# Position-major projections of a two-block transformer kernel: strips of 512 columns in two slabs of half the rows, in place of slabs of 256 columns

## The chip, the cores and the metric

One core of a Trainium2 chip. The metric is device time in microseconds of one execution. TensorE does the matmuls, VectorE (DVE), ScalarE (ACT) and GpSimd (POOL) the rest; SyncE issues the loads.

## The reference, cut to what matters

Two blocks run one after the other on 256 positions with 1024 features, in float32. What the change touches are the projections whose results are wanted with positions on the partitions:

```python
# first block
h = rmsnorm(x, norm1_g); u = h @ w_in                    # 1024 -> 7168
x_rnn, g_rnn, q, k, v, g_br = split(u)                   # q, k, v: 3 x 1024 columns
ya = rg_lru(causal_dwconv(x_rnn), ...) * gelu(g_rnn)     # scan over positions
q, k = rmsnorm per head of 128; yb = causal attention(q, k, v), 8 heads
x = x + (sigmoid(g0) * (ya @ w_proj_rnn) + sigmoid(g1) * (yb @ w_proj_attn)) @ w_out
x = x + (gelu(dwconv(h2 @ w_up)) * (h2 @ w_gate)) @ w_down
# second block
proj = rmsnorm_2(x) @ w_in_2                             # 1024 -> 3488
qa, ka, va, q_lat, kv_lat, k_r, g_a, g_b = split(proj)   # the first 1440 columns up to g_a
# rotary positions on qa, ka; sliding window attention with sinks
# norms of q_lat (384) and kv_lat (256), w_uq, w_ukv, a second attention, gates, w_out, an FFN
```

## The kernel before

Weights come through a ring of RING = 3 slots of 128x2048 float32 (1 MB), in the order of PLAN. A slab of kind "cols" is 256 columns (WIDE) of all 1024 rows, laid out as 8 row tiles k of 128x256. SyncE's `load(s)` waits for lo_ready of slab s-3 and issues two DMAs of 512 KB. ScalarE's `pre(s)` (L428) makes whi, a rounded copy, once the slab has landed and TensorE has finished slab s-3; VectorE's `pre(s)` (L795) makes wlo = raw - whi. TensorE waits for wlo and then multiplies three times per tile (`three`, L1288 to L1290: hi x hi, the low part of one, the low part of the other), 48 matmuls of 256 columns per slab.

A slab that is wanted with features on the partitions has the weights stationary (`feature_tiles`). The position-major ones, slabs S_Q to S_GATE-1 (9 to 20: q, k and v) and S2_SEQ to S2_GA-1 (six slabs, 1440 columns, the last 160 wide), have the activations stationary and the weights moving (`positions`): for each of 8 row tiles, two halves of 128 positions, each into one half of the bank ps[g % 2], where g counts the groups. So successive slabs alternate between ps0 and ps1, and a slab waits (`bank_ready`) until the group before last has been copied out. After each slab ScalarE copies two pieces of 128x256 out (`evac_qkv`, L568; in the second block L698), scaled by a column.

Order of the work around them, as written out for each engine:
- ScalarE, slabs 9 to 16: pre(s+3), the evacuation, four squares with sums per slab (L588, for the norms of the heads), then for slabs 9 to 11 the decays of two chunks (L559, L560), from slab 12 on the square root of one recurrent chunk (L577). Slabs 17 to 20: pre(s+3), a wait for chunk 4 + s - S_V (v overwrites the tile of the decays), evacuation, root.
- VectorE, slabs 9 to 20: pre(s+3), and from slab 12 on one recurrent chunk (L941 to L945, with the scan L944); at slab 17 also the scaling of k (L958).
- GpSimd: for each chunk the split into high and low part (L1206, L1208). The first attention's copies on ScalarE (L464, L465) stand behind a wait for the last of these, ya_lo.
- TensorE: attention step 0 (transposes into PST = ps2, L1362) ahead of slab S_GATE = 21, step 1, which needs ScalarE's copy of them, ahead of slab 22.
- Second block: the matmuls for the sums of squares (`sums`, L1330, L1332) stand inside slab S2_SEQ+1 ahead of k = 6 and wait for GpSimd's fold (L1193, L1195). ScalarE takes the roots of them before its first evacuation. GpSimd rotates qa behind the evacuations of slabs 0 and 1 of this stretch, ka behind that of slab 2 (L1237 to L1242, `rotate`). TensorE's step 100, ahead of slab S2_GA+1, waits for rope_q, the end of these rotations; step 101 in the middle of that slab needs ScalarE's copy of its transposes (L467). ScalarE, behind the last evacuation, computes and applies the norms of the latents (L703 to L713), then the tanh of a gate (L768), then that copy.

Banks ps2 to ps7 belong to attention, sums and the FFN's down projection; PST is ps2, the scores are in ps3 and ps7, the transposed probabilities in ps4 and ps6, the outputs in ps5.

Of the kernel before, what the change touches and what calls it, by code (L numbers as in the profile page):

```python
# [16 lines left out]
P = 128  # L17
# [3 lines left out]
KD = D // P  # L21
# [24 lines left out]
def slab_plan():  # L46
# [3 lines left out]
    plan += [("w_in", "cols", WIDE * i) for i in range(8, 28)]  # L50
# [3 lines left out]
    plan += [("w_in_2", "cols", WIDE * i) for i in range(6)]  # L54
# [18 lines left out]
S2_OSWA, S2_OMLA, S2_OUT = FFN1 + 50, FFN1 + 52, FFN1 + 54  # L73

# [84 lines left out]
def program(nc, t):  # L159
    f32, f32r = mybir.dt.float32, mybir.dt.float32r  # L160
    ALU, ACT, AX = mybir.AluOpType, mybir.ActivationFunctionType, mybir.AxisListType.X
    with ExitStack() as ctx:
# [93 lines left out]
        ps = [ctx.enter_context(nc.psum_tensor(f"ps{i}", [P, 512], f32)) for i in range(8)]  # L256
        PST, PSS, PSPT, PSPV, PSA, PSB = ps[2], (ps[3], ps[7]), (ps[4], ps[6]), ps[5], ps[6], ps[7]
# [70 lines left out]
        def _(sp_eng):  # L328
# [7 lines left out]
            def load(s):  # L336
# [11 lines left out]
                if kind == "cols":  # L348
# [65 lines left out]
        def _(e):  # L414
# [148 lines left out]
            def evac_qkv(s, dst, i):  # L563

                g = GROUP_OF[(s, 0)]
                e.wait_ge(group_done, g + 1)
                for h in range(HALVES):
                    ins = e.activation(dst[:, h, WIDE * i:WIDE * i + WIDE], ps[g % 2][:, 256 * h:256 * h + 256],  # L568
                                       ACT.Copy, scale=rstd_sq[:, h:h + 1])
                free_bank(ins)  # L570
                e.wait_ge(bank_free["act"], emptied(g)[1])
# [9 lines left out]
            for s in range(S_Q, S_V):  # L581
# [3 lines left out]
                evac_qkv(s, dst, i)  # L585
                for h in range(HALVES):
                    for hd in (2 * i, 2 * i + 1):
# [10 lines left out]
            for s in range(S_V, S_GATE):  # L598
                pre(s + 3)
                e.wait_ge(ya_ready, 4 + s - S_V + 1)  # L600
                evac_qkv(s, v_s, s - S_V)
# [86 lines left out]
            for s in range(S2_SEQ, S2_GA):  # L688
# [4 lines left out]
                g = GROUP_OF[(s, 0)]  # L693
                i = s - S2_SEQ
                width = min(WIDE, SEQ_COLS - WIDE * i)
                e.wait_ge(group_done, g + 1)
                for h in range(HALVES):
                    ins = e.activation(u2[:, h, WIDE * i:WIDE * i + width], ps[g % 2][:, 256 * h:256 * h + width],  # L698
                                       ACT.Copy, scale=rstd_sq[:, h:h + 1])
                free_bank(ins)  # L700
# [485 lines left out]
        def _(e):  # L1186
# [63 lines left out]
            for a in range(2):  # L1250
                e.wait_ge(bank_free["act"], U2_FREE[a])
# [5 lines left out]
            e.wait_ge(bank_free["act"], U2_FREE[2])  # L1257
# [27 lines left out]
        def _(e):  # L1285
# [6 lines left out]
            def bank_ready(g):  # L1292

                if g >= 2:
                    who, n = emptied(g - 2)
                    e.wait_ge(bank_free[who], n)
# [26 lines left out]

            def sums(n, seq):
# [9 lines left out]
            def att(step):  # L1334
                kind_base = 0 if step < 100 else 100
                u = unit_of(step)
                if u is not None and not (8 <= u < 16 and u % 2):
# [4 lines left out]
                    if u == 0:  # L1342
                        e.wait_ge(qk_scaled, 1)
                    if u == 8:
# [317 lines left out]
```

## Time and profile before

| | us |
|---|---|
| median of 3 runs | 858.81 (857.94 to 859.26) |
| span of the profiled execution | 857.9 |
| TensorE busy | 826.2 |
| VectorE busy | 562.5 |
| ScalarE busy | 449.7 |
| GpSimd busy | 109.3 |

The busy time of TensorE is that of pipelined matmuls, whose ends overlap: the distance from start to start is what one of them takes. A row of a timeline gives the start in us from the start of the span, the duration, the engine, the line of the kernel, what is written from what, and in brackets the idle time before it with its releaser.

### The profile page before, as it was taken

What the parts mean: (1) busy time and instruction counts of PE and PEld (TensorE: products, weight loads), DVE (VectorE), ACT (ScalarE), POOL (GpSimd) and SP (SyncE); (2) the same over time, 40 slices, a digit from 0 to 9 for tenths busy, and PEclk for the clock granted to TensorE, in tenths of its full rate; (3) what the DMA queues carried; (4) which work ended last, traced back from release to release, by engine and by line L of the source; (5) the groups of instructions that cost most, each with busy time, mean ns of one, the idle gap of its engine ahead of it and who ended that gap; (6) DMA issues with size and microseconds to landing.
All of it is one profiled execution on the core that took longest, in us unless ns stands there. A gap on an engine that the chain in (4) does not pass through costs nothing.

```text
span 857.9 us, 15943 instructions
## 1 busy us (share of the span) xinstructions
PE 826.2 (96%) x6412; PEld 799.8 (93%) x6412; DVE 562.5 (66%) x711; ACT 449.7 (52%) x645; POOL 109.3 (13%) x118
## 2 busy tenths in 40 slices
PE   4999999999999999999999999999999999999996
PEld 4999999999999999999999998889899999999994
DVE  4795499476567777766777645777777555555553
ACT  4668984556435444334435656766555443444333
POOL 2130055000021000000000691400012000000000
PEclk9999999999999999999999999999999999999998
DMA  9987988666879788888888693674469798888841
GB/s 224 214 196 157 198 188 176 131 142 131 182 172 184 149 186 182 171 191 188 178 176 173 136 211 80 139 154 99 112 139 192 153 198 189 192 181 184 180 95 49
DMA packets 121857, 140.90 MB, mean 164 GB/s; under 512 B 5459, under 2 KB 112979, under 8 KB 121812
## 3 DMA queue, kind: packets, MB, share of 16 engines
q1 hardware_dynamic: 121668, 140.17, 77.1%
q8 instruction: 32, 0.52, 0.3%
q14 instruction: 13, 0.11, 0.1%
q10 hardware_dynamic: 144, 0.10, 0.0%
HBM read 139.20 MB, written 1.05 MB: 163 GB/s over the span
## 4 chain that ended last, share of the span: by engine, by line
PE 76%; ACT 9%; DVE 8%; issue 2%; DMA 2%; POOL 1%; SPq 1%; DVEq 0%; ACTq 0%; POOLq 0%
PE ps L1288 24%; PE ps L1290 24%; PE ps L1289 24%; ACT whi L428 3%; DVE wlo L795 3%; DMA raw<-in_w_in 2%; POOL vv L1193 1%; ACT pT L588 1%; PE ps L1397 1%; SPq L334 1%; PE ps L1383 1%; PE ps L1373 1%; ACT gate L560 1%; PE ps L1362 0%; ACT pr L491 0%
## 5 line engine op out<-in xcount | busy, mean ns | idle before, releaser
L1288 PE MATMUL ps<-ahi,whi 128*128 128x256 f32 x1600 | 458.9, 287 | 15.3 <-DVE alo L810 12.8
L1289 PE MATMUL ps<-alo,whi 128*128 128x256 f32 x1600 | 454.1, 284 | 0.0
L1290 PE MATMUL ps<-ahi,wlo 128*128 128x256 f32 x1600 | 454.1, 284 | 0.0
L795 DVE TENSOR_TENSOR wlo<-raw,whi 128x2048 fp32r<-128x2048 f32 x131 | 301.5, 2303 | 202.3 <-ACT whi L428 202.0
L428 ACT ACTIVATE whi<-raw 128x2048 fp32r<-128x2048 f32 x131 | 250.3, 1911 | 211.0 <-PE ps L1290 200.8
L1288 PEld LDWEIGHTS ps<-ahi,whi 128*128 128x128 f32 x1600 | 308.6, 193 | 17.7 <-DVE wlo L871 12.8
L1289 PEld LDWEIGHTS ps<-alo,whi 128*128 128x128 f32 x1600 | 308.6, 193 | 0.6
L1290 PEld LDWEIGHTS ps<-ahi,wlo 128*128 128x128 f32 x1600 | 308.4, 193 | 0.0
L1288 PE MATMUL ps<-whi,ahi 128*128 128x256 f32 (+3 forms) x396 | 124.5, 314 | 0.9 <-ACT qk L568 0.4
L1290 PE MATMUL ps<-whi,alo 128*128 128x256 f32 (+3 forms) x396 | 123.4, 312 | 0.0
L1289 PE MATMUL ps<-wlo,ahi 128*128 128x256 f32 (+3 forms) x396 | 123.3, 311 | 0.0
L1288 PEld LDWEIGHTS ps<-whi,ahi 128*128 128x128 f32 x396 | 75.8, 191 | 6.4 <-issue 2.2
L1290 PEld LDWEIGHTS ps<-whi,alo 128*128 128x128 f32 x396 | 75.8, 191 | 4.0
L1289 PEld LDWEIGHTS ps<-wlo,ahi 128*128 128x128 f32 x396 | 75.9, 192 | 3.4
L1193 POOL TENSOR_TENSOR vv<-vv 128x512 f32<-128x512 f32 x12 | 22.2, 1847 | 259.2 <-ACT vv L445 258.6
L655 ACT ACTIVATE qk<-qk 128x512 f32<-128x512 f32 x22 | 13.9, 632 | 43.8 <-DVE qk L1070 32.9
L1216 POOL TENSOR_TENSOR alo<-gate,ahi 128x512 fp32r<-128x512 f32 x4 | 8.7, 2180 | 162.8 <-ACT ahi L613 162.8
L1206 POOL CAST ahi<-pr 128x256 fp32r<-128x256 f32 x8 | 17.1, 2135 | 67.7 <-DVE pr L945 67.7
L1074 DVE TENSOR_TENSOR qk<-qk 128x512 f32<-128x512 f32 x22 | 15.2, 692 | 9.0 <-ACT qk L655 7.8
L810 DVE SCALAR_TENSOR_TENSOR alo<-x_res,params,ahi 128x256 fp32r<-128x256 f32 x32 | 18.9, 640 | 1.4 <-ACT ahi L441 1.3
L441 ACT ACTIVATE ahi<-x_res,params 128x256 fp32r<-128x256 f32 x32 | 14.1, 496 | 9.0 <-DVE x_res L992 7.2
L474 ACT ACTIVATE pT<-ps 128x384 f32<-128x384 f32 x24 | 11.6, 484 | 13.4 <-PE ps L1383 13.3
(188 smaller groups left out, 654.9 us busy)
## 6 DMA issues: line engine op xcount, KB each, us to landing
raw<-in_w_in SPq DMA_DIRECT2D x84, 512.0 KB, 6.7
raw<-in_w_up SPq DMA_DIRECT2D x44, 512.0 KB, 6.4
raw<-in_w_gate SPq DMA_DIRECT2D x44, 512.0 KB, 6.5
raw<-in_w_down SPq DMA_DIRECT2D x44, 512.0 KB, 6.0
raw<-in_w_out SPq DMA_DIRECT2D x16, 512.0 KB, 6.2
raw<-in_w_proj_rnn SPq DMA_DIRECT2D x8, 512.0 KB, 5.7
raw<-in_w_proj_attn SPq DMA_DIRECT2D x8, 512.0 KB, 5.8
raw<-in_w_o_swa SPq DMA_DIRECT2D x4, 512.0 KB, 6.3
```

The lines of the kernel that those rows point to most:

```text
L428: e.activation(whi[slot][:, :], raw[slot][:, :], ACT.Copy).then_inc(hi_ready, 1)
L441: e.activation(h_dst[:, c, :], X[:, c, :], ACT.Copy, scale=gains[:, c:c + 1]).then_inc(h_hi, 1)
L474: e.activation(pT[:, u % 2, :], PSPT[u % 2][:, 0:3 * P], ACT.Copy).then_inc(aPTe, 1)
L655: e.activation(buf, buf, func).then_inc(f_glu, 1)
L795: e.tensor_tensor(wlo[slot][:, :], raw[slot][:, :], whi[slot][:, :].bitcast(f32), ALU.subtract).then_inc(lo_ready, 1)
L810: e.scalar_tensor_tensor(lo_dst[:, c, :], X[:, c, :], gains[:, c:c + 1], hi_src[:, c, :].bitcast(f32), ALU.mult, ALU.subtract).then_inc(h_ ...
L1074: e.tensor_tensor(actf, cv, gt, ALU.mult).then_inc(f_act, 1)
L1193: e.tensor_tensor(SQ[:, 0:2, :], SQ[:, 0:2, :], SQ[:, 2 * i:2 * i + 2, :], ALU.add).then_inc(folded, 1)
L1206: e.tensor_copy(pairs[1][0][:, m, :], ya).then_inc(ya_hi, 1)
L1288: e.matmul(out, lhs[0], rhs[0], start=first, stop=False, skip_group_check=True)
L1289: e.matmul(out, lhs[0], rhs[1], start=False, stop=False, skip_group_check=True)
L1290: return e.matmul(out, lhs[1], rhs[0], start=False, stop=last, skip_group_check=True)
```

## The change

A position-major slab is now a "strip" half: 512 columns of half of the rows (4 row tiles of 128x512, again 1 MB). Two slabs after one another, first rows 0 to 511 and then 512 to 1023, make a strip. Each of the two halves of positions has a bank of its own; strips go to (ps2, ps3) and (ps4, ps5) in turn. A slab is 24 matmuls of 512 columns. The last strip of the second block is 416 columns wide in both of its slabs, in place of 256 and 160. ScalarE evacuates a strip after its second slab with two instructions of 512 (or 416) columns, and takes the eight squares of its four heads then. A third or later strip waits for the evacuation of the strip before last. GpSimd's rotations of qa wait for strip 0, those of ka for strip 1 (slab 3 of the stretch). The attention steps 0 and 100 wait also for the evacuation of the last strip that used ps2. The sums stand in the same slab, ahead of its third row tile.

```diff
-    plan += [("w_in", "cols", WIDE * i) for i in range(8, 28)]
+    plan += [("w_in", "strip", (2 * WIDE * (4 + i // 2), i % 2)) for i in range(12)]
+    plan += [("w_in", "cols", WIDE * i) for i in range(20, 28)]
...
-    plan += [("w_in_2", "cols", WIDE * i) for i in range(6)]
+    plan += [("w_in_2", "strip", (2 * WIDE * (i // 2), i % 2)) for i in range(6)]
...
+        def strip_banks(strip):
+            return (ps[2], ps[3]) if strip % 2 == 0 else (ps[4], ps[5])
...
+                if kind == "strip":
+                    col, half = arg
+                    width = strip_width(s)
+                    view = r[:, 0:4 * width].rearrange("p (k n) -> p k n", k=4)
+                    src = w.rearrange("(b k a p) n -> b a p k n", b=2, a=2, p=64)[half]
+                    halves(slot, lambda a: src[a][:, :, col:col + width], view)
...
-            def evac_qkv(s, dst, i):
+            def evac_strip(s, dst, col):
 
                 g = GROUP_OF[(s, 0)]
+                width = strip_width(s)
                 e.wait_ge(group_done, g + 1)
-                for h in range(HALVES):
-                    ins = e.activation(dst[:, h, WIDE * i:WIDE * i + WIDE], ps[g % 2][:, 256 * h:256 * h + 256],
-                                       ACT.Copy, scale=rstd_sq[:, h:h + 1])
-                free_bank(ins)
+                for h, bank in enumerate(strip_banks(strip_of(s))):
+                    free_bank(e.activation(dst[:, h, col:col + width], bank[:, 0:width], ACT.Copy,
+                                           scale=rstd_sq[:, h:h + 1]))
                 e.wait_ge(bank_free["act"], emptied(g)[1])
...
-                evac_qkv(s, dst, i)
+                if i % 2:
+                    evac_strip(s, dst, 256 * (i - 1))
                 for h in range(HALVES):
-                    for hd in (2 * i, 2 * i + 1):
+                    for hd in range(2 * i - 2, 2 * i + 2) if i % 2 else ():
...
-                evac_qkv(s, v_s, s - S_V)
+                if (s - S_V) % 2:
+                    evac_strip(s, v_s, 256 * (s - S_V - 1))
...
+                if (s - S2_SEQ) % 2:
+                    evac_strip(s, u2, WIDE * (s - S2_SEQ - 1))
...
-                e.wait_ge(bank_free["act"], U2_FREE[a])
+                e.wait_ge(bank_free["act"], U2_FREE[1])
...
-            e.wait_ge(bank_free["act"], U2_FREE[2])
+            e.wait_ge(bank_free["act"], U2_FREE[3])
...
-                if g >= 2:
+                if GROUPS[g][0] in (S_GATE, S_GATE + 1):
+                    e.wait_ge(bank_free["act"], emptied(GROUP_OF[(S_RI, 6 + GROUPS[g][0] - S_GATE)])[1])
+                elif GROUPS[g][0] in (S2_GA, S2_GA + 1):
+                    e.wait_ge(bank_free["dve"], emptied(GROUP_OF[(FFN1, 2 * STEPS - 2 + GROUPS[g][0] - S2_GA)])[1])
+                elif g >= 2:
...
+            def strips(s, act, ready):
+
+                strip, half = strip_of(s), PLAN[s][2][1]
+                width = strip_width(s)
+                if half == 0 and strip >= 2:
+                    e.wait_ge(bank_free["act"], emptied(GROUP_OF[(s - 3, 0)])[1])
+                for k in range(4):
+                    ready(4 * half + k)
+                    for h, out in enumerate(strip_banks(strip)):
+                        ins = three(out[:, 0:width], tuple(a[:, 4 * half + k, P * h:P * h + P] for a in act),
+                                    weights(s % RING, k, slice(0, width), width), k == 0 and half == 0,
+                                    k == 3 and half == 1)
+                ins.then_inc(group_done, 1)
...
                     if u == 0:
                         e.wait_ge(qk_scaled, 1)
+                        e.wait_ge(bank_free["act"], emptied(GROUP_OF[(S_GATE - 3, 0)])[1])
                     if u == 8:
                         e.wait_ge(rope_q, 1)
+                        e.wait_ge(bank_free["act"], emptied(GROUP_OF[(S2_GA - 1, 0)])[1])
...
+                if kind == "strip":
+                    strips(s, act, lambda k: (hook() if hook and k % 4 == 2 else None, ready(k)))
+                    return
```

## Rows read from the trace of the kernel before

**Rows 1.** The page: busy time of the engines, and the ending chain by engine.
```profile
PE 826.2 (96%) x6412; PEld 799.8 (93%) x6412; DVE 562.5 (66%) x711; ACT 449.7 (52%) x645; POOL 109.3 (13%) x118
...
PE 76%; ACT 9%; DVE 8%; issue 2%; DMA 2%; POOL 1%; SPq 1%; DVEq 0%; ACTq 0%; POOLq 0%
```

**Rows 2.** Timeline of TensorE, slabs 10 to 12: start us, us, instruction.
```profile
78.00 0.28 PE L1288 MATMUL ps<-whi,ahi 128*128 128x256 f32 x1
...
95.28 0.28 PE L1288 MATMUL ps<-whi,ahi 128*128 128x256 f32 x1
```

**Rows 3.** The chain that ended last, 147 to 152 us: start us, us, what.
```profile
147.43 2.40 POOL ahi L1206
149.91 0.74 POOL alo L1208
...
151.70 0.93 PE ps L1362 x4
```

**Rows 4.** Groups of VectorE by line, 105 to 148 us: busy, mean ns, idle before.
```profile
L795 DVE TENSOR_TENSOR wlo<-raw,whi 128x2048 fp32r<-128x2048 f32 x8 | 18.3, 2283 | 0.0
...
L941 DVE SCALAR_TENSOR_TENSOR gate<-gate,xa 128x256 f32<-128x256 f32 x8 | 4.4, 544 | 2.1 <-ACT sm L577 2.0
```

**Rows 5.** Timeline of VectorE, the first recurrent chunk.
```profile
105.46 0.43 DVE L941 SCALAR_TENSOR_TENSOR gate<-gate,xa 128x256 f32<-128x256 f32 x1 [1.95 <-ACT sm L577]
```

**Rows 6.** Groups of ScalarE by line, 75 to 105 us.
```profile
L568 ACT ACTIVATE qk<-ps,rstd_sq 128x256 f32<-128x256 f32 x8 | 3.2, 455 | 0.0
```

**Rows 7.** Busy time by window: TensorE, weight load, VectorE, ScalarE, GpSimd, granted clock, DMA.
```profile
149.50:151.70 2.20, 0.01 (x2) 0.04 (x1) 0.91 (x4) 0.88 (x3) 1.05 (x2) 1.00 0.85 156
151.70:155.30 3.60, 3.60 (x16) 3.41 (x17) 1.28 (x4) 3.59 (x5) 0.00 (x0) 0.53 1.12 243
```

**Rows 8.** Timeline of TensorE at the sums of the second block.
```profile
484.28 0.61 PE L1330 MATMUL ps<-ones,vv 128*128 128x1 f32 x4 [1.24 <-POOL vv L1195]
```

**Rows 9.** Timeline of TensorE, the 512 column matmuls of the last loop.
```profile
683.85 0.40 PE L1288 MATMUL ps<-whi,ahi 128*128 128x512 f32 x1
...
689.32 0.28 PE L1288 MATMUL ps<-ahi,whi 128*128 128x256 f32 x1
```

**Rows 10.** Timeline of TensorE, the 160 column slab, its first and the one after its last.
```profile
504.30 0.24 PE L1288 MATMUL ps<-whi,ahi 128*128 128x160 f32 x1
...
509.63 0.32 PE L1288 MATMUL ps<-ahi,whi 128*128 128x256 f32 x1
```

**Rows 11.** Timeline of ScalarE: evacuations, 256 columns twice, and a 512 column copy.
```profile
81.97 0.81 ACT L568 ACTIVATE qk<-ps,rstd_sq 128x256 f32<-128x256 f32 x2
82.81 0.31 ACT L588 ACTIVATE pT<-qk 128x128 f32<-128x128 f32 x1
...
519.58 0.58 ACT L467 ACTIVATE qkT<-ps 128x512 f32<-128x512 f32 x1
```

**Rows 12.** Timeline of GpSimd, the rotations of q and k.
```profile
486.96 0.46 POOL L1237 TENSOR_TENSOR gate<-qk,ropeA 128x128 f32<-128x128 f32 x1 [2.73 <-ACT qk L698]
...
503.56 0.47 POOL L1237 TENSOR_TENSOR gate<-qk,ropeA 128x128 f32<-128x128 f32 x1
...
506.43 0.32 POOL L1237 TENSOR_TENSOR gate<-qk,ropeA 128x64 f32<-128x64 f32 x1
...
512.15 2.46 POOL L1242 TENSOR_TENSOR vv<-gate 128x64 f32<-128x64 f32 x1
```

**Rows 13.** Groups of VectorE by line, 487 to 515 us.
```profile
L795 DVE TENSOR_TENSOR wlo<-raw,whi 128x2048 fp32r<-128x2048 f32 x6 | 14.4, 2405 | 12.2 <-ACT whi L428 12.2
```

**Rows 14.** Timeline of TensorE, first transposes and first scores of the second attention.
```profile
515.43 0.60 PE L1362 MATMUL ps<-ident,vv 128*128 128x128 f32 x4
...
520.21 0.48 PE L1372 MATMUL ps<-qkT 64*128 64x128 f32 x2 [1.32 <-ACT qkT L467]
```

**Rows 15.** The chain that ended last, 512 to 520 us.
```profile
512.10 0.57 ACT qk L698 x2
...
519.67 0.48 ACT qkT L467
```

More of the change, by code:

```diff
@@ L73, with strip_width, strip_of @@
 S2_OSWA, S2_OMLA, S2_OUT = FFN1 + 50, FFN1 + 52, FFN1 + 54
+def strip_width(s):
+    return SEQ_COLS - 4 * WIDE if S2_GA - 2 <= s < S2_GA else 2 * WIDE
+def strip_of(s):
+    if S_Q <= s < S_GATE:
+        return (s - S_Q) // 2
+    if S2_SEQ <= s < S2_GA:
+        return (s - S2_SEQ) // 2
+    return None
 def group_plan():
@@ L347, in load @@
                 w = t[name][0]
-                if kind == "cols":
+                if kind == "strip":
[4 more added lines that the diff above has]
+                    halves(slot, lambda a: src[a][:, :, col:col + width], view)
+                elif kind == "cols":
                     width = min(WIDE, w.shape[1] - arg)
@@ L692, in _ @@
                     e.wait_ge(rstd2_ready, 2)
[L693 to L700, printed above, removed]
+                if (s - S2_SEQ) % 2:
+                    evac_strip(s, u2, WIDE * (s - S2_SEQ - 1))
             e.wait_ge(bank_free["act"], U2_FREE[5])
@@ L1448, in slab @@
                                             ready=at)
-                    elif kind == "cols":
-                        width = min(WIDE, t[PLAN[s][0]].shape[2] - PLAN[s][2])
-                        if s == S2_GA - 1:
-                            width = SEQ_COLS - PLAN[s][2]
-                        ins = positions(out, slot, KD, WIDE, act, slice(0, width), [(0, 0), (1, 256)],
-                                        ready=at)
                     elif kind == "rows3":
```

## The prediction, written before the change was run

> **What bounds the kernel now.** I read the page's engine and chain lines first [rows 1]. TensorE is busy 96% of the span, but only 76% of the chain that ended last runs through it; the rest has to be placed, because a shorter matmul helps only where TensorE is what ends last. So I went to the two stretches that the change touches: slabs 9 to 20 (q, k, v of the first block, 72.5 to 143.5 us) and slabs S2_SEQ to S2_GA-1 (472.8 to 509.6 us).
>
> In the first stretch TensorE runs evenly, 144 matmuls between 78.00 and 95.28, 120 ns each, 5.76 us per slab of 48 [rows 2]. But the chain there is not TensorE's [rows 3]: it goes through VectorE's recurrent chunks (L941 to L945), GpSimd's split of the last chunk (147.43 to 150.65), ScalarE's copy of the first transposes, and then TensorE, which has stood idle since 149.50. VectorE from 105.5 to 148 works without a pause: its only wait is 2.0 us for ScalarE's first square root at L577 [rows 4], before chunk 0 begins at 105.46 [rows 5]. And what delays that root is ScalarE itself, which from 75 to 105 has practically no idle time [rows 6]. So this stretch has three stages in line: ScalarE until 105, VectorE until 147.4, GpSimd and ScalarE until 151.7. TensorE waits 2.2 us at the end, and then runs 3.4 us at a granted clock of 0.53, that is nearly all at the lower level, 1.2 GHz [rows 7].
>
> In the second stretch TensorE stops 1.24 us, until GpSimd's fold of the squares is done at 484.24 [rows 8]. From there to 509.6 TensorE is the bound. Behind it stand two other users of the results: GpSimd's rotations and ScalarE's norm of the latents.
>
> **Matmul cost.** In the last loop the same work already comes in pieces of 512 columns: 24 matmuls from 683.85 to 689.32, 228 ns each [rows 9]. Two of 256 columns take 240 ns, so a slab of 24 takes 5.47 us, 0.29 less. The old last slab of the second stretch is 160 wide and takes 5.33 us (504.30 to 509.63, 111 ns each) for far fewer columns [rows 10]. The new last strip has 48 matmuls of 416 columns; on the line through 256 (120) and 512 (228) that is 187.5 ns, 9.0 us, against 5.76 + 5.33 = 11.1. TensorE's work falls by 12 x 0.29 = 3.5 us in the first stretch and by 4 x 0.29 + 2.1 = 3.3 us in the second, 6.8 in all. As bounds I keep 0.2 and 0.4 us per slab, which is 5 to 9 us in all.
>
> The Trainium skill (TensorE: Matmul & The Clock Gate, "Back-to-back issue gap") gives an isolated gap of N/2.4 + 2.5 ns; by it a 512 column matmul would save only 2.5 ns over two of 256, some 1.1 us over the 432 matmuls that go. The rows show 12 ns, so its sum is too small here.
>
> **First stretch: where the 3.5 us go.** What counts is when chunk 0 starts. ScalarE's work for slabs 9 to 12 keeps its order, its 16 squares and its decays. Only the evacuations change: eight of 128x256, 0.455 each [rows 6], become four of 128x512. The nearest row is the 128x512 copy out of PSUM at L467, 0.58 us without a scale column [rows 11]; with one I take 0.1 more. Counted from start to start, two evacuations and the wait behind them took 0.84 us (the next instruction starts at 82.81, the pair at 81.97 [rows 11]), and a new pair takes some 1.25. That is 2 x (1.68 - 1.25) = 0.8 us saved, bounds 0.4 and 1.2. ScalarE doesn't wait for TensorE at any of these steps, since slabs 9 to 12 end at 77.6, 83.0, 88.5 and 94.0 and ScalarE asks for them at 80.2, 84.0, 92.5 and 96.3. So chunk 0 starts at about 104.6 in place of 105.46. After it VectorE's own queue is unchanged: eight wlo of 2.28 us [rows 4], eight chunks, the scaling of k. It sets the rest: 0.8 us earlier everywhere, so the last GpSimd split ends at 149.8 and TensorE resumes at 150.9 in place of 151.70.
>
> TensorE gets to the same place much sooner: 12 x 5.47 from 72.1 is 137.7; there it waits about 1 us for the wlo of slab 21, which stands behind the scaling of k on VectorE, and after slab 21 it idles from 145.1 to 150.9. The pause grows from 2.2 to 5.8 us. Of 3.5 us this stretch gives 0.8. The banks ask for nothing: strip 2 needs strip 0's evacuation (about 87 us) at 94 and strip 4 strip 2's (109.6) at 116. A strip of v writes over four decay chunks, but its wait for ya_ready at slab 18 and 20 covers them, as before. The DMAs move as many bytes in fewer, longer rows, for slots that come free as early; I cost them at nothing, hidden by the slab of lead that VectorE keeps, and if that cover is gone a late slab costs TensorE about its own lateness there, out of the pause that follows.
>
> **Second stretch.** The fold on GpSimd doesn't change. TensorE gets to the sums after 36 matmuls of 228 ns (8.2 us) in place of 84 of 120 (10.1): it arrives 1.9 us earlier and waits 3.1 in place of 1.24 us [rows 8]. Half of the second slab is still to do. From 485.08 on there are 12 x 0.228 + 2 x 5.47 + 9.0 = 22.7 us in place of the 24.55 to 509.63: 1.9 us gained.
>
> Two chains then meet at the first attention step in slab S2_GA+1. ScalarE's chain (evacuation of the last strip, squares, roots, norms, tanh, copy at 519.67 [rows 15]) starts 1.9 us earlier, less 0.3 for two evacuations of 416 in place of 160 columns: 1.6 gained. GpSimd's rotations used to start at 486.96, after slab one's evacuation, and to end at 514.61 [rows 12]. They now start after strip 0's, behind the second slab, a 1.9 us whi copy and 1.25 us of evacuation: about 491.3. A rotation alone takes 2.87 us (503.56 to 506.43), a 64-wide one about 2.0: 15.5 us for four and two. The rest of the old 27.65 us are operations of 2.4 to 2.5 us in place of about 0.4, one for each of the six wlo that ran beside them [rows 12, 13], some 2.05 us each. The later start meets four and a half: 491.3 + 15.5 + 9.2 = 516.0, bounds 515.0 and 517.5. TensorE used to reach its transposes at 515.43, just behind them [rows 14]; now it gets there at 513.5 and waits 2.5 us. That is a new wait: behind it on TensorE are 24 matmuls of the slab and the first scores, on ScalarE the copy of qkT. Scores come at 516.0 + 0.4 + 3.0 = 519.4 in place of 520.21 [rows 14], 0.8 gained; ScalarE and VectorE are 1.6 ahead, and the idle pieces at 535 and 547 give TensorE part of it, so I take 1.2 for this stretch, bounds 0.5 and 1.9.
>
> **The clock.** Two pauses (3.1 and 2.5 us) come in where the old run had 1.24 and 1.3 and kept the clock at 2.4 GHz; the one pause of 2.2 us was followed by 3.4 us at 1.2 GHz [rows 7]. Such a stretch costs 0.47 x 3.6 = 1.7 us where TensorE is the bound. I expect one more than before of the two, so +1.7; bounds none and two. The pause of 5.8 us replaces one that already had its stretch.
>
> The Trainium skill (TensorE: Matmul & The Clock Gate, "Why this matters for your kernels") asks that TensorE be left no long pauses between bursts of matmuls. It speaks against this change; in this trace the shorter pause of 2.2 us was already enough. What follows from it is the third case below.
>
> **Sum.** -0.8 - 1.2 + 1.7 = -0.3 us against a profiled span of 857.9, which stands 0.9 below the median of the runs, 858.8. I carry the difference over: 858.5.
>
> **The rivals.**
> - No further stretch at 1.2 GHz: -2.0, 856.8. For it: pauses of 1.24 and 1.3 left the clock alone.
> - Two further stretches: +1.4, 860.2. For it: both pauses are longer than the 2.2 us that did it once.
> - Slower, through GpSimd: the rotations start 4.3 us later and are stretched by every wlo. If they end after 517.5, with a stretch at 1.2 GHz ahead of them that delays strip 0 as well, the scores come after 522 and the loss isn't made up: +2.5 to +3, 861.5. It decides from a rotation end that is 2.5 us later than TensorE's arrival, and more than 1.5 us after the old one.
> - The change brings what TensorE saves: -6.8, 852.0. It would need VectorE's chunk chain to get shorter or not to be on the path. Against it: TensorE's wait at 151.7 is already there.
>
> **How the numbers follow.** Forecast (-0.3) 0.38; no further stretch 0.17; two 0.22; GpSimd 0.13; full gain 0.10. A measurement can tell about 0.2%, 1.7 us. Faster by more: no further stretch and full gain, 0.27. Within: forecast and two stretches, less a little, 0.58. Slower: 0.15. The range leaves out the full gain and the far end of the GpSimd case: from 858.8 - 3.2 (0.4 us more from ScalarE and 0.7 more in the second stretch on top of -2.0) = 855.6 to 861.2.
>
> **What would show it.** Right: matmuls of 228 ns, slab 21 ending near 145, VectorE's first chunk at 104.6 and its last at 146.5, a pause near 5.8 us before 151; sums again at 484.3; rotations from 491 to 516 and a pause of TensorE before the transposes. Wrong: chunk 0 earlier than 104 or later than 105.3; wlo of 512-wide slabs late; rotations done before 513.5; or a granted clock of 1 all through.

## The result, and the profile after

The change made the kernel slower: 859.79 us (median of 20 runs, 856.35 to 864.76) against 857.84 for the kernel before, run beside it (20 runs, 855.77 to 862.07), ratio 1.0027 [1.0015, 1.0040]. The forecast was 0.3 below. The runs also lie further apart, by their standard deviation 2.3 us in place of 1.4. The profiled execution took 859.98, 858.2 of it span, so 1.8 us lie around the span.

The page (busy time, then the ending chain):

```profile
PE 820.5 (96%) x5980; PEld 778.2 (91%) x5980; DVE 562.9 (66%) x711; ACT 446.1 (52%) x627; POOL 105.6 (12%) x118
...
PE 78%; DVE 9%; ACT 5%; POOL 4%; issue 2%; DMA 2%; SPq 0%; DVEq 0%; ACTq 0%; POOLq 0%
```

TensorE has 5.7 us less to do than in [rows 1] and still ends no earlier; GpSimd's share of the chain rises from 1% to 4%. The timeline of the changed kernel at the places of [rows 2, 5, 8, 10 to 12, 14]:

```profile
71.65 0.40 PE L1308 MATMUL ps<-whi,ahi 128*128 128x512 f32 x1
...
76.46 1.28 ACT L583 ACT_TABLE_LOAD   x1
...
85.05 1.92 ACT L452 ACTIVATE whi<-raw 128x2048 fp32r<-128x2048 f32 x1 [1.44 <-DMA raw<-in_w_in]
86.87 1.25 ACT L593 ACTIVATE qk<-ps,rstd_sq 128x512 f32<-128x512 f32 x2
...
105.73 0.43 DVE L961 SCALAR_TENSOR_TENSOR gate<-gate,xa 128x256 f32<-128x256 f32 x1 [4.11 <-ACT sm L601]
...
151.91 0.88 PE L1402 MATMUL ps<-ident,qk 128*128 128x128 f32 x3 [5.44 <-ACT qkT L489]
...
484.27 0.27 PE L1368 MATMUL ps<-ones,vv 128*128 128x1 f32 x1 [3.09 <-POOL vv L1215]
...
493.08 1.35 POOL L1257 TENSOR_TENSOR gate<-qk,ropeA 128x128 f32<-128x128 f32 x1 [8.87 <-ACT qk L593]
...
500.51 0.35 PE L1308 MATMUL ps<-whi,ahi 128*128 128x416 f32 x1
...
509.54 0.28 PE L1308 MATMUL ps<-ahi,whi 128*128 128x256 f32 x1
...
517.33 0.32 POOL L1262 TENSOR_TENSOR vv<-gate 128x64 f32<-128x64 f32 x1
...
517.90 0.41 PE L1402 MATMUL ps<-ident,vv 128*128 128x128 f32 x2 [2.45 <-POOL vv L1262]
...
521.33 0.37 PE L1412 MATMUL ps<-qkT 64*128 64x128 f32 x1
...
547.64 0.41 PE L1402 MATMUL ps<-ident,vv 128*128 128x128 f32 x2 [0.42 <-issue]
```

In the kernel before, the table load, the same whi copy and that last row stand at:

```profile
76.89 1.28 ACT L559 ACT_TABLE_LOAD   x1
...
86.54 1.90 ACT L428 ACTIVATE whi<-raw 128x2048 fp32r<-128x2048 f32 x1
...
547.52 0.52 PE L1362 MATMUL ps<-ident,vv 128*128 128x128 f32 x3 [0.95 <-issue]
```

At 151.9, 484.3, 509.5 and 547.6 TensorE is where it was, to 0.2 us. But two profiles are not aligned at their start. The table load that ScalarE does ahead of its first decays stands behind the same work in both kernels; it comes at 76.46 here and at 76.89 before. Counted from it, TensorE resumes after 75.45 us in place of 74.81: the first stretch is 0.64 us longer, not shorter. What TensorE saved stands in brackets: its three pauses grew from 2.2 to 5.44, from 1.24 to 3.09, and the 1.32 us ahead of the scores [rows 14] became 2.45 ahead of the transposes. The windows over the pauses and over what follows them (the column after GpSimd's is the granted clock):

```profile
146.50:151.90 5.40, 0.00 (x0) 0.02 (x1) 4.10 (x6) 2.13 (x5) 3.12 (x2) 0.97 0.97 204
151.90:155.30 3.40, 3.39 (x16) 3.22 (x16) 0.94 (x3) 3.39 (x5) 0.00 (x0) 0.55 1.10 243
481.20:484.20 3.00, 0.00 (x0) 0.00 (x0) 0.00 (x0) 0.58 (x1) 2.78 (x3) 1.00 1.04 229
485.30:489.60 4.30, 4.30 (x14) 3.35 (x13) 3.62 (x3) 0.63 (x2) 0.00 (x0) 0.60 0.30 62
```

The half clock behind 151.9 is the stretch of [rows 7]. The one at 485 is new. At 4.3 x (1 - 0.60) it took 1.7 of the 1.9 us that the strips gain between the sums and 509.6.

### The profile page after: what moved, and what is told of

Its sections match the earlier page's. It is cut to its first block, busy times and chain, and to the rows that moved or that the text cites. A ratio compares the mean times of both kernels' runs of the same rounds, so it can differ in the third digit from the quotient of the medians.

```text
span 858.2 us, 15047 instructions
## 1 busy us (share of the span) xinstructions
PE 820.5 (96%) x5980; PEld 778.2 (91%) x5980; DVE 562.9 (66%) x711; ACT 446.1 (52%) x627; POOL 105.6 (12%) x118
## 4 chain that ended last, share of the span: by engine, by line
PE 78%; DVE 9%; ACT 5%; POOL 4%; issue 2%; DMA 2%; SPq 0%; DVEq 0%; ACTq 0%; POOLq 0%
PE ps L1308 25%; PE ps L1309 24%; PE ps L1310 24%; DVE wlo L815 4%; ACT whi L452 2%; DMA raw<-in_w_in 2%; POOL vv L1213 1%; PE ps L1413 1%; POOL gate L1259 1%; PE ps L1402 1%; PE ps L1437 1%; PE ps L1423 1%; ACT ahi L465 1%; PE ps L1412 1%; POOL gate L1260 1%
## 5 line engine op out<-in xcount | busy, mean ns | idle before, releaser
L1308 PE MATMUL ps<-whi,ahi 128*128 128x512 f32 (+2 forms) x252 | 99.2, 394 | 0.5 <-DVE wlo L815 0.4
L1309 PE MATMUL ps<-wlo,ahi 128*128 128x512 f32 (+2 forms) x252 | 98.5, 391 | 0.0
L1310 PE MATMUL ps<-whi,alo 128*128 128x512 f32 (+2 forms) x252 | 98.1, 389 | 0.0
L1308 PEld LDWEIGHTS ps<-whi,ahi 128*128 128x128 f32 x252 | 48.1, 191 | 10.8 <-DVE wlo L815 1.0
L1310 PEld LDWEIGHTS ps<-whi,alo 128*128 128x128 f32 x252 | 48.2, 191 | 9.3
L1309 PEld LDWEIGHTS ps<-wlo,ahi 128*128 128x128 f32 x252 | 48.1, 191 | 8.4
```

What stands on the lines that cost most here:

```text
L1308: e.matmul(out, lhs[0], rhs[0], start=first, stop=False, skip_group_check=True)
L1309: e.matmul(out, lhs[0], rhs[1], start=False, stop=False, skip_group_check=True)
L1310: return e.matmul(out, lhs[1], rhs[0], start=False, stop=last, skip_group_check=True)
```

## The experiments

Twelve kernels ran, each in interleaved rounds with the kernel before, and were profiled once. "Minus before" is the distance to the median of the kernel before in the same rounds (857.84 for the change, 857.83 for the next four, then 857.73, 858.06 and, for best2, 857.53); the clock is the mean granted clock of a kernel's runs. A stretch of 3.4 us at half clock lowers it by 0.002 (1.7 of 858). It counts stretches in idle time too, and some that no edit touches: all profiles have half clock in the last 13 us, and that of the change, unlike that of the kernel before, has a stretch at about 22 us.

| kernel | us | minus before | ratio | clock |
|---|---|---|---|---|
| before (beside the first four) | 857.83 | | | 0.9935 |
| the change | 859.79 | +1.95 | 1.0027 [1.0015, 1.0040] | 0.9890 |
| s1_only | 858.90 | +1.07 | 1.0012 [1.0001, 1.0022] | 0.9916 |
| s2_only | 860.44 | +2.61 | 1.0025 [1.0011, 1.0040] | 0.9892 |
| s2_hyb | 856.18 | -1.65 | 0.9988 [0.9975, 1.0001] | 0.9918 |
| sq_late | 860.30 | +2.47 | 1.0028 [1.0019, 1.0037] | 0.9872 |
| fill3 | 856.26 | -1.47 | 0.9975 [0.9964, 0.9986] | 0.9952 |
| before_fill | 856.79 | -0.94 | 0.9981 [0.9967, 0.9994] | 0.9955 |
| hyb_fill | 855.06 | -2.67 | 0.9963 [0.9951, 0.9975] | 0.9957 |
| before_rot | 858.24 | +0.51 | 0.9998 [0.9986, 1.0011] | 0.9937 |
| pe_less | 856.75 | -1.31 | 0.9984 [0.9972, 0.9997] | 0.9900 |
| best | 853.26 | -4.80 | 0.9943 [0.9926, 0.9960] | 0.9960 |
| before_sq | 856.04 | -2.02 | 0.9983 [0.9970, 0.9997] | 0.9953 |
| best2 | 852.34 | -5.19 | 0.9943 [0.9928, 0.9958] | 0.9948 |

### One stretch alone: s1_only and s2_only

```diff
# s1_only: strips in slabs 9 to 20 alone, its evacuations with them
-    plan += [("w_in_2", "strip", (2 * WIDE * (i // 2), i % 2)) for i in range(6)]
+    plan += [("w_in_2", "cols", WIDE * i) for i in range(6)]
# s2_only: strips in the second block's stretch alone
-    plan += [("w_in", "strip", (2 * WIDE * (4 + i // 2), i % 2)) for i in range(12)]
-    plan += [("w_in", "cols", WIDE * i) for i in range(20, 28)]
+    plan += [("w_in", "cols", WIDE * i) for i in range(8, 28)]
```

> Strips in the first stretch only (slabs 9 to 20), the second stretch as before. Theory A, chains and pauses: TensorE saves 3.5 us and loses them in the pause before about 151.9; VectorE's first chunk starts within 0.3 us of 105.5; the time is within 1 us of the kernel before, plus at most one stretch at the lower clock (1.7 us) in part of the executions. Theory B, the loss lies in the first stretch (late loads, ScalarE): this kernel is 2 us or more slower than before and the other half is not.

> Strips in the second stretch only (S2_SEQ to S2_GA-1), the first as before. Theory A, chains and pauses: a pause of 3.1 us before the sums and one of 2 to 3 us before the transposes, each followed by up to 3.4 us at the lower clock; with none the span is 1 us shorter than before, with one equal, with two 1.5 to 3 us longer; the median 0 to 2.5 us above before, with more spread than before. Theory B: within 0.5 us of before.

Each half alone is slower than before, though each takes over 3 us of work from TensorE. s1_only came out at +1.07, as theory A has it with a part of a stretch, but its chunk 0 started at 106.01, 0.5 us from 105.5 and not within 0.3. s2_only's +2.61 is just over theory A's 2.5. Windows of s1_only over the end of its pause of 5.45 us and behind it:

```profile
149.00:150.00 1.00, 0.00 (x0) 0.00 (x0) 1.00 (x2) 0.16 (x1) 1.00 (x1) 0.50 1.11 239
150.00:152.20 2.20, 0.01 (x1) 0.04 (x1) 0.91 (x4) 0.89 (x3) 1.05 (x2) 0.50 0.82 156
152.00:154.00 2.00, 1.81 (x9) 1.75 (x9) 0.00 (x0) 1.97 (x4) 0.00 (x0) 0.50 1.05 249
154.00:156.00 2.00, 2.00 (x11) 1.91 (x10) 1.33 (x4) 2.00 (x3) 0.00 (x0) 0.57 1.08 220
```

The half clock lasts until nearly 156 here, 6.8 us in all, but half of it lies in the pause, where it costs nothing: it began at 148.9, and TensorE resumed at 152.19. From there to the sums are 332.65 us, in the kernel before 332.58 (151.70 to 484.28). s2_only: full clock behind its pause of 3.08 us at the sums, a pause of 2.68 us at the transposes, then half clock until 520:

```profile
516.00:518.00 2.00, 2.00 (x13) 2.00 (x14) 0.00 (x0) 1.99 (x4) 1.78 (x9) 0.63 0.03 8
518.00:520.00 2.00, 2.00 (x11) 2.00 (x11) 0.14 (x1) 1.82 (x2) 1.09 (x5) 0.51 0.00 0
```

### Finer start of the second stretch: s2_hyb

```diff
-    plan += [("w_in_2", "strip", (2 * WIDE * (i // 2), i % 2)) for i in range(6)]
+    plan += [("w_in_2", "cols", WIDE * i) for i in range(2)]
+    plan += [("w_in_2", "strip", (2 * WIDE * (i // 2), i % 2)) for i in range(2, 6)]
...
-                e.wait_ge(bank_free["act"], U2_FREE[1])
+                e.wait_ge(bank_free["act"], U2_FREE[a])
```

> Strips in the first stretch as in the change; in the second the first two slabs stay 256 columns wide (banks ps0, ps1) and slabs 2 to 5 are strips, so the sums come after 84 matmuls of 256 columns and GpSimd's rotations start after slab one, as before. Theory A: pause at the sums 1.2 us, clock kept, rotations from about 487 to 514.6, TensorE reaches the transposes at about 513; the first scores at about 518.5, that is 1.5 us before the kernel before and 2.8 before the change; the median 2 to 3.5 us under the change. A rival, that the matmuls of 512 columns or the banks themselves cost the time: same as the change within 1 us.

It is 3.6 us under the change, a little over the 2 to 3.5 of theory A, and the rival is out. The first scores came at 517.59, 0.9 earlier than expected; a pause of 2.24 us for the rotations was left. s2_only (first fence) and s2_hyb (second) have the sums at the same time, so they can be read side by side:

```profile
483.65 0.61 PE L1375 MATMUL ps<-ones,vv 128*128 128x1 f32 x4 [3.08 <-POOL vv L1224]
...
490.89 1.35 POOL L1266 TENSOR_TENSOR gate<-qk,ropeA 128x128 f32<-128x128 f32 x1 [7.29 <-ACT qk L604]
...
515.89 0.63 PE L1408 MATMUL ps<-ident,vv 128*128 128x128 f32 x4 [2.68 <-POOL vv L1271]
...
520.82 0.48 PE L1418 MATMUL ps<-qkT 64*128 64x128 f32 x2
```

```profile
483.67 0.61 PE L1383 MATMUL ps<-ones,vv 128*128 128x1 f32 x4 [1.24 <-POOL vv L1230]
...
486.35 0.46 POOL L1272 TENSOR_TENSOR gate<-qk,ropeA 128x128 f32<-128x128 f32 x1 [2.73 <-ACT qk L594]
...
514.16 0.63 PE L1417 MATMUL ps<-ident,vv 128*128 128x128 f32 x4 [2.24 <-POOL vv L1277]
...
517.59 0.48 PE L1427 MATMUL ps<-qkT 64*128 64x128 f32 x2
```

Rotations that start 4.5 us earlier end only 1.7 earlier, because six of their operations take 2.25 to 2.5 us, with wlo copies beside them, against four and one of 1.35; that is 1.7 of the 3.2 us between the scores. The other 1.5 lie between transposes and scores (4.93 against 3.43), where s2_only has the half clock.

### Later rotations alone: before_rot

```diff
-                e.wait_ge(bank_free["act"], U2_FREE[a])
+                e.wait_ge(bank_free["act"], U2_FREE[1 + a])
...
-            e.wait_ge(bank_free["act"], U2_FREE[2])
+            e.wait_ge(bank_free["act"], U2_FREE[3])
```

> The kernel before with one thing changed: GpSimd's rotations of qa wait for the evacuation of one slab later, and those of ka too, so that they start at about 489.6 in place of 486.96. Nothing of the computation changes. If the rotations end the chain (theory A): they end near 516.5 in place of 514.61, TensorE waits 1 to 2 us at the transposes, the scores start 1.5 to 2 us later (522), and the time is 1 to 2 us over the kernel before (ratio 1.001 to 1.0025). If ScalarE's chain ends last anyway (theory B): the scores start at 520.5 at most, no difference.

Theory B. The rotations start 2.8 us later (489.77) and end 1.2 later (515.83); TensorE waits 0.35 us for them, and the scores come at 520.25, where they were [rows 14]:

```profile
515.98 0.63 PE L1362 MATMUL ps<-ident,vv 128*128 128x128 f32 x4 [0.35 <-POOL vv L1242]
520.25 0.48 PE L1372 MATMUL ps<-qkT 64*128 64x128 f32 x2 [0.77 <-ACT qkT L467]
```

A delay of the rotations costs nothing while ScalarE's copy is later still. In this kernel it could hold back only what TensorE gains.

### Work in the pauses: fill3, before_fill, hyb_fill

```diff
+            def fill(s, count):
+                out = ps[GROUP_OF[(s, 0)] % 2]
+                for _ in range(count):
+                    e.matmul(out[:, :], pairs[0][0][:, 0, 0:P], whi[s % RING][:, 0:512], start=True, stop=True,
+                             skip_group_check=True)
...
+                    if u == 1:
+                        fill(S_GATE + 1, 22)    # 8 in before_fill
...
+                        fill(S2_GA + 1, 10)     # 9 in hyb_fill, none in before_fill
+# fill3 alone: 12 more into ps[0] ahead of the wait for sq_fold
```

> The changed kernel with matmuls of 512 columns put into TensorE's three pauses: 12 ahead of the sums in the second block's first stretch, 10 ahead of the wait for the rotations, 22 ahead of the wait for ScalarE's copy of the first attention's transposes. They write a free bank that is written over afterwards; nothing of the computation is left out or changed. At 228 ns they fill 2.7, 2.3 and 5.0 us, a little less than the pauses of 3.1, 2.45 and 5.4 us. Theory A (the pauses are followed by stretches at 1.2 GHz, and these take the time and give the spread): the granted clock is 1.0 through 145 to 157 and 482 to 495, the mean clock of the runs is 0.994 or more, the median lies 2.5 to 4.5 us under the changed kernel's (855.5 to 857.5), ratio to the kernel before 0.996 to 0.999. Theory B (the later rotations and the ScalarE chain alone, the clock falls whatever TensorE does): the same clock and the same time as the changed kernel, 859.5 to 860.5. Theory C (the filler delays the work behind it): 861 or more.

> The kernel before with 8 matmuls of 512 columns (1.8 us) in its one pause of 2.2 us, ahead of the wait for ScalarE's copy of the first attention's transposes. Their results are written over; nothing else changes. Theory A: no half-clock stretch behind 151.7, mean clock up by 0.001 to 0.002, 0.7 to 1.7 us under the kernel before (ratio 0.998 to 0.999). Theory B (the clock falls for another reason, such as what the work behind the pause is): still a stretch of 3.4 us there and no difference.

> The strips in the first stretch, and in the second slabs 0 and 1 still of 256 columns with strips only from slab 2 on, with matmuls of 512 columns in the two pauses that this version has: 9 ahead of the wait for the rotations, 22 ahead of the first attention's copy. Nothing of the computation is left out. Theory A (both causes are real and independent: later rotations, and the clock behind the pauses): 1.5 to 3 us under the same version without filler (856.2), so 853 to 854.7, ratio 0.995 to 0.9965, mean clock 0.994 or more. Theory B (only the order of the rotations matters): 856, no difference to the version without filler.

Theory A in fill3 and before_fill. In hyb_fill the sign and the clock are theory A's, but the gain over s2_hyb is 1.0 us by the distances, not 1.5 to 3, and the median (855.06) misses 853 to 854.7. The same stretches in fill3: the granted clock is 1.00 in all of them.

```profile
147.00:151.50 4.50, 4.16 (x19) 3.11 (x17) 3.31 (x5) 2.03 (x5) 3.14 (x2) 1.00 0.96 188
151.50:155.00 3.50, 3.48 (x28) 3.44 (x29) 1.33 (x4) 3.49 (x5) 0.00 (x0) 1.00 1.11 250
...
484.00:489.00 5.00, 5.00 (x24) 4.14 (x23) 4.74 (x4) 2.81 (x4) 0.00 (x0) 1.00 0.12 24
```

44 useless matmuls took the changed kernel from 1.95 us above the kernel before to 1.47 below it, 3.4 us, and its standard deviation from 2.3 to 0.9. The mean clock rose from 0.9890 to 0.9952, and the other engines' busy times are the same to 1.1 us; the 3.4 us are the clock's. Not all of them belong to the change, as the old kernel had a stretch to clear too. Eight such matmuls in the old kernel's one pause gave 0.94, and the window behind it:

```profile
151.00:154.50 3.50, 3.50 (x29) 3.45 (x29) 1.33 (x4) 3.49 (x5) 0.00 (x0) 1.00 1.10 242
```

So 3.4 - 0.9 = 2.5 us are what the further stretches cost the change, and with the clock cleared in both, fill3 is 0.5 under before_fill: without the clock there is no slowdown.

What one stretch costs can be read between TensorE's resumption behind the first pause and the sums, the same work in all fourteen profiles. In fill3:

```profile
151.51 0.66 PE L1417 MATMUL ps<-ident,qk 128*128 128x128 f32 x4 [0.35 <-ACT qkT L489]
...
482.52 0.61 PE L1380 MATMUL ps<-ones,vv 128*128 128x1 f32 x4 [0.42 <-POOL vv L1215]
```

That is 331.01 us. The six profiles with full clock behind the pause have 330.97 to 331.02, the eight with half clock 332.36 to 332.80: some 1.5 us.

With the clock out of the way, what the strips are worth can be read at last. From the sums to the transposes of 544 to 547 fill3 takes 61.8 us against 63.3 in before_fill, 1.45 gained in the second stretch; from the table load to TensorE's resumption it takes 75.22 against 74.76, 0.46 lost in the first. With rotations as early as before (hyb_fill) the second stretch takes 61.15: the later rotations cost 0.66 by the traces, and hyb_fill is 1.7 under before_fill by the medians. Of 6.8 us, no more than that was ever on the path.

### Is TensorE on the path in the first stretch: pe_less

```diff
# on fill3; the third product (alo x whi) is left out in slabs 13 to 20
+                        if S_RNN < s < S_GATE:
+                            e.matmul(out[:, 0:width], lhs[0], rhs[0], start=k == 0 and half == 0, stop=False,
+                                     skip_group_check=True)
+                            ins = e.matmul(out[:, 0:width], lhs[0], rhs[1], start=False, stop=k == 3 and half == 1,
+                                           skip_group_check=True)
+                            continue
```

> The changed kernel with the filler matmuls in its three pauses, and in slabs 13 to 20 the third product (low part of the activations x high part of the weights) left out, so part of k and all of v lack that term: 8 slabs x 8 matmuls x 228 ns = 14.6 us less work of TensorE in the first stretch. Theory A (VectorE's chain of chunks ends the first stretch, TensorE is off the path there): TensorE waits for the wlo of every slab, slab 21 still starts at 139.7 to 140.1, the resume after ScalarE's copy stays at 151.5 to 152, and the median is within 1 us of the version with filler alone (856.3). Theory B (TensorE's work is on the path there): 5 us or more faster, 851 or less.

Theory A on what counts. 14.6 us of matmuls gone, and the median is 0.2 (by the distances) to 0.5 above fill3. (The mean clock of 0.9900 doesn't speak against it: its two further half-clock stretches, of 6.8 us each at about 108 to 115 and 139 to 146, lie where TensorE is off the path.) ScalarE's copy behind the last split, in fill3 and in pe_less:

```profile
150.71 0.38 ACT L488 ACTIVATE qkT<-ps 128x256 f32<-128x256 f32 x1 [2.15 <-POOL alo L1228]
```

```profile
150.63 0.38 ACT L488 ACTIVATE qkT<-ps 128x256 f32<-128x256 f32 x1 [2.15 <-POOL alo L1228]
```

Where I was wrong: TensorE waited for the wlo of some slabs only (five waits from 97 to 140), and it did not resume at 151.5 to 152 but at 153.56. It had run slab 21 at half clock behind a pause of 4.7 us, so the 22 filler matmuls began at 148.54 and outlasted the wait they were to fill. Filler has to be sized for the pause.

### The start of chunk 0: sq_late, before_sq, best, best2

```diff
# sq_late (on the change) and before_sq (on before): root 0 ahead of slab 12's squares
+                if s == S_RNN:
+                    e.wait_ge(t_ready, KD)
+                    rnn_chunk(0)
                 for h in range(HALVES):
...
# best (on hyb_fill, 13 filler): also whi(16) ahead of the squares, root 1 between them
+                    pre(S_RNN + 4)
...
+                    if s == S_RNN and h == 0:
+                        rnn_chunk(1)
# best2 (on best, 11 filler): the same order in slabs 14 and 16
```

> The change, with ScalarE's first square root of a recurrent chunk ahead of the eight squares of slab 12 in place of behind them. Theory A, the first stretch is ScalarE's until the first root and then VectorE's: chunk 0 starts 3.5 us earlier (102.2), everything up to TensorE's resumption is 3.5 us earlier (148.4), the time falls by 3 to 3.5 us against the change. Rival, the stretch ends by TensorE or by loads: no gain over 1 us.

The root alone moved chunk 0 to 101.34, but VectorE then waited for whi(16), behind the eight squares:

```profile
101.34 0.43 DVE L963 SCALAR_TENSOR_TENSOR gate<-gate,xa 128x256 f32<-128x256 f32 x1 [0.64 <-ACT sm L601]
106.58 2.29 DVE L817 TENSOR_TENSOR wlo<-raw,whi 128x2048 fp32r<-128x2048 f32 x1 [2.83 <-ACT whi L452]
```

TensorE resumed at 150.00. Of these 1.9 us only 0.7 are the edit's: counted from the table load it is 74.77 in place of 75.45, and the rest is that this profile reached the stretch earlier. Nothing reached the median, which is what the rival forecast, but by another way: the longer half clock took 0.4 us ahead of the sums and 1.0 behind them. Windows 147 to 154 and 482 to 489, 7 us each, were nearly whole at half clock:

```profile
147.00:154.00 7.00, 4.00 (x17) 3.85 (x18) 3.04 (x8) 4.86 (x7) 1.85 (x2) 0.51 1.01 209
482.00:489.00 7.00, 6.20 (x18) 5.07 (x19) 3.56 (x3) 0.63 (x2) 0.72 (x1) 0.54 0.45 97
```

> The kernel before, with the square root of chunk 0 ahead of the four squares of slab 12 on ScalarE. Nothing is left out. Four squares with their sums take about 1.9 us. Theory A: chunk 0 at about 103.6 in place of 105.5, the resume at about 149.9 in place of 151.7, where TensorE arrives at 149.5, so its pause of 2.2 us shrinks to 0.4 us and with it goes the stretch at 1.2 GHz: 2.5 to 3.6 us under the kernel before, ratio 0.996 to 0.997. Theory B (VectorE then waits for whi(16), as it did behind the eight squares): 0 to 1 us.

Between the two theories: 2.0 us gained. Counted from the table load chunk 0 came 1.75 us earlier (26.83 for 28.57), about as expected, but VectorE then waited 1.1 us for whi(16) and 0.6 for the next root, and TensorE resumed only 0.55 us earlier (74.26). The larger part is the clock: the pause of 1.64 us was followed by full clock. It is more than the strips gave with filler on both sides, by moving three lines.

> The version with slabs 0 and 1 of the second stretch at 256 columns, strips elsewhere and filler in the pauses (855.06), with ScalarE's order around slab 12 changed: the square root of chunk 0, then the whi copy of slab 16, then four squares, the root of chunk 1, four squares; 13 filler matmuls in place of 22 in the first pause. Nothing is left out. Theory A (the start of chunk 0 sets the end of the first stretch, VectorE then runs without a pause): chunk 0 at 101.3 to 102 in place of 105.4 to 106.5, no wait of VectorE for whi(16), the resume about 148 to 148.6, and the median 3 to 3.8 us lower, 851.3 to 852.2, ratio 0.992 to 0.9925. Theory B (another chain takes over behind VectorE, the loads or the scaling of k): at most 1.5 us lower, 853.5 or more.

Between the two theories: chunk 0 came 3.4 us earlier against TensorE's first matmul (90.3 after it, 93.8 in fill3), the median 1.8 lower than hyb_fill, 2.1 by the distances. The part that was lost stands on VectorE, chunk 2 behind its root, which ScalarE began at 114.79:

```profile
115.29 0.43 DVE L982 SCALAR_TENSOR_TENSOR gate<-gate,xa 128x256 f32<-128x256 f32 x1 [2.60 <-issue]
```

> The version before it (853.26) with ScalarE's order of slab 12 also used at slabs 14 and 16: root of the even chunk, whi copy of the slab after next but two, four squares, root of the odd chunk, four squares (slab 16: root, then eight squares); 11 filler matmuls in the first pause in place of 13. Nothing is left out. There VectorE had waited 2.6 us for the root of chunk 2 (115.29), behind eight squares. Theory A (the time of the chunks' roots sets the end of the first stretch): no such wait, the resume 1.7 to 2.5 us earlier against TensorE's first matmul (about 136.4 after it in place of 138.4), median 851 to 852, ratio 0.991 to 0.993. Theory B (the squares, pushed back, hold the scaling of k and a v evacuation, and the end stays): 853 to 853.5, no difference.

That wait is gone. TensorE resumes at 146.86, 135.3 us after its first matmul in place of 138.4; but 1.5 of these 3.1 us lie ahead of the stretch (first matmul to table load 63.3 in place of 64.9), so the edit's part is 1.6, just under the 1.7 expected. The median fell by 0.9 (0.4 by the distances), to above theory A's 852, which the intervals of six runs each don't tell from nothing. The pause of 1.93 us that its 11 filler matmuls left was followed by half clock, the one of 2.37 that 13 left in best was not:

```profile
146.80:150.30 3.50, 3.44 (x15) 3.26 (x15) 1.01 (x3) 3.47 (x6) 0.00 (x0) 0.52 1.09 246
```

```profile
150.90:154.30 3.40, 3.40 (x27) 3.35 (x28) 1.33 (x4) 3.39 (x5) 0.00 (x0) 1.00 1.09 243
```

best and best2 are faster than both kernels: 4.8 and 5.2 us under the kernel before, about 7 under the change. Of the ways to say what ends the first stretch, this is the shortest: from chunk 0's start to the end of the last split are 45.2 us in the kernel before (105.46 to 150.64), 45.1 in the changed one (105.73 to 150.85), 45.1 in pe_less and 45.2 in best2 (100.66 to 145.90). TensorE's load changes by 18 us between them. Where VectorE has to wait inside the chain it is longer: 46.4 in before_sq, 47.1 in best, 47.6 in sq_late.

## Why the prediction was wrong, step by step

The direction was wrong: -0.3 was forecast, +1.95 came. Two terms of the sum failed. The first stretch was to give 0.8 us and cost 0.6, because loads costed at nothing stood on ScalarE's chain; and the clock, +1.7, came to about 2.5. The second stretch gave 1.45 for 1.2. Together 0.6 - 1.45 + 2.5 = 1.7, close to the 1.95 measured. By the number the outcome lies halfway between the rival of two further stretches (+1.4) and that through GpSimd (+2.5); by the mechanism it is nearer to the first.

- **What bounds the stretches, matmul cost: right.** 512 columns take 227 ns (168 of them, starts from 71.65 to 109.56), 416 take 188 (500.51 to 509.54, 48). The pauses came out at 5.44, 3.09 and 2.45 us where 5.8, 3.1 and 2.5 were forecast, each behind the engine named; pe_less shows that TensorE is not on the path in the first.
- **First stretch, loads costed at nothing: wrong, by 1.4 us.** The evacuations gave what was forecast: 1.25 us a pair, 0.74 in all. But whi(13), ScalarE's rounded copy of slab 13, waited 1.44 us for its load at 85.05, on the ScalarE chain that leads to chunk 0. So from the table load to chunk 0 are 29.27 us in place of 28.57, and everything behind follows. It is no accident of one profile: in all nine kernels with strips in the first stretch whi(13) waits, 1.1 to 1.8 us, and in none of the five without. The load was asked for as early as before, 0.5 us behind the table load. What moved is ScalarE: the evacuation and squares of slab 9 (81.97 to 84.55 in the kernel before) now stand behind slab 10, so it is ready for whi(13) at 83.61 where it was at 86.54, 2.5 us earlier counted from the table load. In the kernel before the load landed at 84.7, 1.8 us ahead of need; here it also landed 0.75 later, which leaves 1.8 - 2.5 - 0.75 = -1.45. The prediction kept the order of ScalarE's work and looked only at its waits for TensorE; the cover that it named, VectorE's slab of lead, was the wrong engine's. Why the load took 0.75 us longer was not tried. In s1_only this is 0.4 of its +1.07; the interval there reaches from 0.1 to 1.9, and the rest stays open.
- **The clock: sized too small, by 0.8 us.** One further stretch, +1.7, was taken from a single profile, as though a pause either had its stretch or not. It is a matter of chance from run to run. The six runs of best stand at 851.4, 853.2 to 853.4 and 855.2 with granted clocks of 0.998, 0.996 and 0.994, one stretch apart each; in its profile the stretches that are left lie where no edit is, at about 22 us and behind 842. And the pause before the transposes, quiet in the profile of the change, had a stretch of its own in s2_only, where the pause before the sums was quiet. Clearing the further ones gave 2.5 us, at some 1.5 each more than one and less than two. The mean clock fell by 0.0045 (0.9935 to 0.9890), worth 2.3 stretches, but it also counts half clock in idle time. That holds for "the pause of 5.8 us replaces one that already had its stretch": s1_only, which has only this pause, loses 0.002 of clock with 6.8 us at half clock, yet the part that costs is no longer than before. This clause was right in cost.
- **Second stretch.** The rotations started at 493.1, not 491.3: the half clock behind the sums delayed strip 0 (from sums to rotations 8.8 us, 7.2 in fill3 and s2_only). The four and a half slow operations were as forecast. They ended at 517.65, just above the upper bound of 517.5, and the scores came 1.1 us later than before. That is the start of the rival through GpSimd, but by 547.6 all but 0.1 was made up, so the place didn't cost what that rival says; it cost 0.66 with the clock clear (fill3 against hyb_fill). With the clock clear, the stretch gave 1.45, near the 1.2 taken.
- **The base.** "0.9 below the median" compared a span with a whole execution. 1.8 us lie around the span, so the profiled execution took about 859.7 and was no typical one: it stood 1.9 above the median of 857.84 measured later. The absolute forecast of 858.5 missed by 1.3, the difference by 2.3, so that 859.79 lies inside the range is in part luck. (The terms of the lower bound add up to 3.1, not 3.2.)

The Trainium skill (TensorE: Matmul & The Clock Gate, "Why this matters for your kernels") asks for no long pauses between bursts. The runs agree, with 3.4 us for three pauses of 2.5 to 5.4 us; but pauses of 2.2 and once of 1.9 were enough, and one of 3.1 (s2_only, at the sums) was not. The same page ("Part 1: The HAM clock gate") says that the number of slow matmuls differs between runs of one kernel; the steps between the runs of best agree, and the spread of the change, 2.3 us and 0.9 with filler, fits.

## What to carry to other kernels

Before making an engine faster, find the wait at the end of its stretch: if it already waits there, the saving goes into the pause, and on TensorE a longer pause can cost clock afterwards. Price that from many runs, not from one profile, and test it with filler matmuls in the pause. When an edit moves work of an engine behind a later slab, ask what that engine now reaches earlier, and whether its load is there. Compare two profiles from a common point just ahead of the edit, not from their start. Then look for the instruction that starts the longest chain; here one square root, queued behind squares nobody was waiting for, gave 2.0 us, more than 432 matmuls fewer.

## What the runs showed of the hardware that was not expected

- Pauses alike in length are not alike in effect: 2.37 us in best was followed by full clock, 1.93 in best2 (both behind filler) by 3.4 us at 1.2 GHz. Behind 5.44 us in the change the half clock took 3.4 us; in s1_only it began inside the pause of 5.45 us, 3.3 us before its end, and took 6.8, of which 3.5 stood behind it.
- A stretch of 3.4 us at half clock cost about 1.5 us where TensorE is the bound (332.36 to 332.80 us against 330.97 to 331.02, fourteen profiles).
- Matmuls whose results nobody reads hold the clock: 8 of them (1.8 us) in a pause of 2.2 us gained 0.9 us of the whole.
- In the trace of the change GpSimd's 128x64 product takes 0.32 us alone and 2.37 beside a wlo copy of VectorE (511.89), so the start of the rotations decides their end only in part: between s2_only and s2_hyb 4.5 us of start were 1.7 of end.
